# Dot products placed ahead of VectorE's waits for projections in a two-layer decoder trunk

**Trace summary.** The page is one execution under the profiler, slowest core; times in us unless marked ns, Lnnn a source line. Parts: engine busy times, 40 slices in busy tenths (PEclk is TensorE's granted clock), DMA queues, the critical chain, the costliest instruction groups (busy, mean ns, idle before and its releaser), DMA issues.

```text
span 2034.3 us, 20696 instructions
## 1 busy us (share of the span) xinstructions
PE 1119.8 (55%) x7409; PEld 663.0 (33%) x7409; DVE 1057.5 (52%) x2929; ACT 276.7 (14%) x761; POOL 1018.6 (50%) x1133
## 2 busy tenths in 40 slices
PE   4988518665885466562686547545198430003454
PEld 3657305543451155451352126333045100000110
DVE  1646896576174067569228053587717328882000
ACT  3121002342110013420110011331001000000000
POOL 2601444433456645236255663344646566665664
PEclk8989557786997777765798767775599665556868
DMA  9847989967999999789999999859999899999998
GB/s 350 293 164 261 409 333 341 397 218 272 358 405 386 370 344 381 262 316 400 351 391 408 368 371 348 316 202 352 371 346 393 331 354 401 373 373 344 360 363 309
DMA packets 199176, 696.14 MB, mean 342 GB/s; under 512 B 23958, under 2 KB 23974, under 8 KB 199074
## 3 DMA queue, kind: packets, MB, share of 16 engines
q0 software_dynamic: 148080, 538.24, 69.4%
q1 hardware_dynamic: 50994, 156.58, 20.8%
HBM read 693.70 MB, written 1.05 MB: 342 GB/s over the span
## 4 chain that ended last, share of the span: by engine, by line
PE 34%; DVE 24%; issue 19%; DMA 7%; POOL 6%; another core or an unknown queue 6%; ACT 4%; SPq 0%; DVEq 0%; ACTq 0%; POOLq 0%
DVE rows L1242 11%; PE ps L727 7%; PE ps L702 6%; PE ps L772 5%; DMA rows<-in_peer_v,v_at 4%; POOL rows L590 4%; PE ps L753 4%; PE ps L648 3%; PE ps L675 2%; ACT diag_eq L1034 2%; PE ps L621 2%; DMA spread_c<-in_w_ada 1%; POOL rows L582 1%; PE ps L717 1%
## 5 line engine op out<-in xcount | busy, mean ns | idle before, releaser
L582 POOL DMA_INDIRECT rows<-in_peer_u,u_at x512 | 483.4, 944 | 562.3 <-DVE dots L1242 342.5
L1242 DVE CUSTOM_DVE_ANT_0 rows<-rows,ps 128x1024 f32<-128x1024 f32 x512 | 593.0, 1218 | 203.9 <-DMA rows<-in_peer_u,u_at 177.3
L590 POOL DMA_INDIRECT rows<-in_peer_v,v_at x512 | 487.2, 952 | 381.6 <-PE ps L772 211.6
L772 PE MATMUL ps<-rows,spread_c 128*32 128x512 f32 x2048 | 343.0, 799 | 226.5 <-DMA rows<-in_peer_v,v_at 184.6
L772 PEld LDWEIGHTS ps<-rows,spread_c 128*32 128x32 f32 x2048 | 74.1, 131 | 463.2 <-issue 459.1
L727 PE MATMUL ps<-hT,wring 128*128 128x128 f32 x1248 | 164.7, 293 | 26.3 <-issue 26.2
L753 PE MATMUL ps<-diag_eq,hc 128*128 128x128 f32 x744 | 117.0, 326 | 108.9 <-ACT diag_eq L1034 69.0
L727 PEld LDWEIGHTS ps<-hT,wring 128*128 128x128 f32 x1248 | 157.7, 208 | 51.7 <-issue 51.5
L753 PEld LDWEIGHTS ps<-diag_eq,hc 128*128 128x128 f32 x744 | 110.6, 237 | 118.2 <-ACT diag_eq L1034 73.5
L702 PE MATMUL ps<-wring,hT 128*128 128x512 f32 x288 | 136.6, 628 | 5.1 <-issue 3.4
L621 PE MATMUL ps<-ident,coef 128*128 128x128 f32 x4 | 1.6, 402 | 232.6 <-issue 228.7
(11 more groups left out here) (221 smaller groups left out, 1185.2 us busy)
## 6 DMA issues: line engine op xcount, KB each, us to landing
wring<-in_w_in SPq DMA_DIRECT2D x43, 1024.0 KB
wring<-in_w_ada SPq DMA_DIRECT2D x37, 1024.0 KB
wring<-in_peer_wq SPq DMA_DIRECT2D x32, 1024.0 KB
wring<-in_w_out SPq DMA_DIRECT2D x13, 1024.0 KB
rows<-in_peer_u,u_at POOLq DMA_INDIRECT x512
rows<-in_peer_v,v_at POOLq DMA_INDIRECT x512
rows<-in_w_ada SPq DMA_DIRECT2D x6, 1024.0 KB, 14.8
spread_c<-in_w_ada SPq DMA_DIRECT2D x5, 1024.0 KB, 6.5
```

The source lines that it names most:

```text
L582: pool.indirect_dma_start(row(n), None, u_rows, bass.IndirectOffsetOnAxis(ap=u_at[:, p % 2, k:k + 1], axis=0)).then_inc(row_landed[n % SLO ...
L590: pool.indirect_dma_start(row(n), None, v_rows, bass.IndirectOffsetOnAxis(ap=v_at[:, p % 2, tok:tok + 1], axis=0)).then_inc(row_landed[n % ...
L772: ins = pe.matmul(ps[32 * g:32 * g + 32, YB + q, :], spread_c[:, g, a, :], row(n)[:, q * 512:q * 512 + 512], start=a == 0, stop=a == 31)
L1242: dve.tensor_tensor_reduce(out=row(n), in0=row(n), in1=h2_shown, scale=1.0, scalar=0.0, op0=ALU.mult, op1=ALU.add, accum_out=dots[:, k:k + ...
```

**Starting point.**

| what | value |
|---|---|
| median of 3 runs | 2037.47 us (2036.26 to 2039.05) |
| the profiled execution | 2036.11 us, span in the trace 2034.3 us |
| busy: TensorE / VectorE / ScalarE / GpSimd | 1119.8 / 1057.5 / 276.7 / 1018.6 us |
| DMA | 696.14 MB, 342 GB/s over the span |
| one dot product (line 1242), 512 of them | 1218 ns mean, 593.0 us in all |
| one gather of `peer_u` (line 582), on GpSimd | 944 ns mean |
| chain that ended last | PE 34%, DVE 24%, issue 19%, DMA 7%, POOL 6% |

**Reference program.**

```python
for l in range(DEPTH):                       # DEPTH = 2
    sh1, sc1, g1, sh2, sc2, g2 = split(silu(c) @ w_ada[l] + b_ada[l])
    h = rms_norm(x) * (1 + sc1) + sh1
    q, k, v, qi, ki, wi, cu = split(h @ w_in[l])
    # q, k: per-head rms norm and rotation; qi, ki: rotation, ki with layer norm
    # score = sum_h wi_h relu(qi_h . ki); the 64 best causal keys stay
    attn = softmax(q k^T over the kept keys) @ v
    conv = silu(layer_norm(conv31(a * sigmoid(g))))        # cu = a | g
    x = x + g1 * (concat(rms(attn), rms(conv)) @ w_out[l])
    h2 = rms_norm(x) * (1 + sc2) + sh2
    e, gate = 16 best of two sets of 128 sub-keys, for each of 8 heads
    act = gelu(einsum('td,thkd->thk', h2, peer_u[e]))      # the dot products
    x = x + g2 * einsum('thk,thkd->td', gate * act, peer_v[e])
```

**Patch.** Five counts in VectorE's order in `first(p)` are changed. They act in parts 2 to 4 only, since part 1 has no earlier part whose dot products could be done.

```diff
@@ -1330,9 +1330,9 @@
                 if p:
-                    more_dots(16)
+                    more_dots(26)
                     glu()
-                    more_dots(14)
+                    more_dots(20)
@@ -1351,7 +1351,7 @@
                 seq_(dve.tensor_copy(pjh[:, 25, :], pjh[:, 24, :]), idx_ready)
-                more_dots(20)
+                more_dots(30)
@@ -1367,13 +1367,13 @@
                 seq_(rotate(t, 0, 16), qk_ready)
-                more_dots(14)
+                more_dots(6)
 
                 if p:
                     index_scores(l, t)
                     more_dots(2)
                     select(t)
-                    more_dots(11)
+                    more_dots(5)
```

**Predicted.** In the first half of parts 2 to 4 VectorE was taken to wait for TensorE and ScalarE's projections. Gross gain 48 us less 21 us of DMA delay gave net 27 us, so 2010 us, range 1985 to 2038.

**Effect.** Slower: a run takes 0.87% more time than it did.

The changed kernel took 2054.41 us (median of 10 runs, 2048.44 to 2066.35) against 2037.53 us for the kernel before (2032.81 to 2042.37): ratio 1.0087, 95% interval 1.0065 to 1.0108, that is 16.9 us slower.

The account below looks back on a forecast made before the run.

Parts of the forecast that it names:

- Less than the idle time each falls into, so by VectorE's order alone they cost nothing: Ahead of the gate, index-key and q/k waits: 10, 6 and 10 added dots, 11.4, 6.9 and 11.4 us, are free.
- The cost as a matter of DMA bandwidth: In parts 2 to 4, added gathers share DMA, so weights and projections come some 7 us late per part, 21 us in all.
- 13.6 MB less 5 MB of spare and 6.8 MB in the ring: Per part, 26 rows (13.6 MB) pulled forward, against about 5 MB of spare DMA and 6.8 MB lent by the 13-row ring.
- 8 fewer dots bring nothing: Behind the last wait, removing 8 dots gains nothing, as index scores already wait for the relu, 4.52 us in part 3.
- The gross gain of 48 us: Gain expected over parts 2 to 4 before the DMA cost: 14 + 14 + 20 = 48 us.
- the forecast's terms (14, 14 and 20 us): 14 from part 2's earlier logits, 14 from logits in parts 3 and 4, 20 from fewer dots after their attention.
- The strongest way to the other side: Gathers take the weights' bandwidth, each q/k projection 18 us late: 54 us lost against 48, 2044 us; slower given 0.20.

**Why the prediction was wrong.**

The forecast was 2010 us, 27 us faster; the kernel took 2054.41 us against 2037.53 us, 16.9 us slower (ratio 1.0087, interval 1.0065 to 1.0108), outside the range of 1985 to 2038 us.

**Main cause.** While GpSimd issues its indirect gathers of `peer_u` rows, TensorE falls to single matmuls of 0.37 us with up to 2.45 us between them, and ScalarE, which feeds TensorE in the q/k stage, stands still for up to 33.87 us at a time. Every dot product put ahead of a projection's wait frees a ring slot and starts one more gather, at 1.242 us each, while that projection is being made. With 26 more the q and k projections came 32.1, 34.0 and 33.2 us later in parts 2, 3 and 4; 26 × 1.242 us is 32.3 us. With a plain DMA of the same size in place of each of these gathers in parts 3 and 4, on the same queue, the stalls of both engines were gone at the same 409 GB/s, and the gate projection ran through in 17.4 us.

**"Less than the idle time each falls into, so by VectorE's order alone they cost nothing": this step failed.** The forecast took the dots put ahead of the three waits as free. It read VectorE's idle time ahead of the three waits (17.41, 10.68 and 20.48 us in part 3) as room. After the change these waits were 18.65, 11.25 and 21.99 us. The idle time was not room: in it the ring is full, the gathers stand still, and TensorE moves. More dots pushed it back whole. In the run with plain DMAs the ten dots added ahead of the gate wait did cost nothing there: it was passed 36.2 us after the start of the half, against 36.6 us before and 49.2 us in the changed kernel.

**The cost as a matter of DMA bandwidth: wrong mechanism and wrong size.** The forecast let projections come 7 us late per part because gathers and weights share the DMA engines; measured, 33 us. The 7 us does not follow from its own terms either: 13.6 MB less 5 MB of spare and 6.8 MB in the ring is 1.8 MB, 4.5 us at 399 GB/s. With half-width gathers, which cut the traffic in the stalls from 409 to 189 GB/s, the changed order still brought q and k 32.3 to 33.4 us later and still took 17 us more (2027.63 against 2010.67 us, one execution each). Bandwidth is not free: with plain DMAs VectorE's dots waited 28.1 us for their tiles in part 3, and the q/k wait was passed after 126.1 us, where the same order with GpSimd filling the tiles took 93.0 us. But with the gathers in place it was not what set the delay.

**"8 fewer dots bring nothing", behind the q/k wait, since the index scores already wait for the relu: wrong as to the wait.** In part 3 the index scores started 21.3 us after the q/k wait instead of 29.3 us, and 19.5 us with the two lowered counts alone. The relu came earlier as well: in part 3 ScalarE, which makes it, stood still ahead of it for 14.5 us before and for 6.0 us with the lowered counts alone. In the total those lowered counts brought no difference; from the q/k wait to the coefficients that run took 1.7, 4.5 and 7.3 us longer.

**The gross gain of 48 us was too low.** The stretches from the q/k wait to the coefficients became shorter by 17.3, 24.0 and 27.4 us, 68.7 us in all. The raised counts bring this: with them alone it was 16.8, 28.8 and 27.9 us. How it divides among the forecast's terms (14, 14 and 20 us) was not measured. It could not make up for the 99.4 us lost ahead of the waits. The difference is 30.7 us in the profiled pair, whose spans differ by 26.4 us; the medians differ by 16.9 us.

**Which half of the change.** The three raised counts alone made the kernel slower by a ratio of 1.0062 (1.0037 to 1.0087); the two lowered counts alone showed no difference (1.0018, 0.9989 to 1.0047).

**The strongest way to the other side had the right direction**, q and k so late that the loss passes the gain, but it too blamed bandwidth, put the delay at 18 us per part and was given 0.20. That its 2044 us lies near the measured time is in part luck: its loss (54 us) and its gain (48 us) were both too small. The trace of before had the sign: in the gate projection of part 3 TensorE's records come singly from 735.1 us on, with "issue" between them, while gathers run, and 78 come in one go once the gathers have ended.

**What to carry to other kernels.**

Idle time ahead of a wait is room only if the engine waited for does not need that same pause; look at what that engine does in it, and at what the work put there would start on a third engine. Where "issue" gaps of a microsecond or more lie between single matmuls, or "remote" gaps of ten and more ahead of ScalarE's work, lay them beside the timeline of indirect gathers and count gathers, not bytes. In this kernel tiles brought by a plain DMA did not hold TensorE up beside a dense stretch, and tiles fetched by an indirect gather did.

**What the runs showed of the hardware.**

- A GpSimd indirect gather of 128 rows starts every 1.24 us with 4 KB rows and every 1.25 us with 2 KB rows (0.94 to 0.95 us busy and 0.30 us between). While gathers follow one another, TensorE falls after a while to one matmul record every 1.4 to 2.8 us, at 189 and at 409 GB/s, and ScalarE stands still for up to 33.87 us; VectorE's dots go on, one every 1.14 us. With plain DMAs from GpSimd's queue at 409 GB/s, or with GpSimd filling tiles, neither engine is held up.
- TensorE does not crawl from the first gather on: in part 3 after, the gathers began at 739.6 us and the projection ran at full pace until about 754 us. What TensorE and ScalarE wait for is not shown by these traces. One candidate is their instructions: the Trainium skill, "Runtime: NRT & Kernel Launch", section "Instruction fetch mechanics", says that each engine's instructions are refilled in 16 KiB blocks through a DMA queue of its own, mostly hidden. The block size agrees with the page of the profile (59 packets, 0.97 MB on one of the two instruction queues, 16.4 KB each). But the times of these packets in the trace of the changed kernel speak against a late block. In part 3 one moved at 761.6 us, in 1.1 us, and TensorE's single matmuls went on until 776.2 us. While ScalarE stood still, from 836.5 to 870.3 us, the two queues moved a packet each, at 836.7 and 838.0 us (0.3 and 1.1 us), and then none until 886.8 us. The cause stays open.
- The Trainium skill, "DMA: Bandwidth & Descriptors", section "Issuing engines are not separate DMA queues", says that transfers of all issuing engines run on the same 16 DMA engines and interleave. The run with plain DMAs agrees: at 404 and 407 GB/s TensorE waited for weights for 6.3 and 6.6 us in the attention halves of parts 3 and 4, up to 3.6 us at a time, and VectorE's dots for their tiles for 28.1 and 26.8 us. This is the cost that the forecast had in mind. How much of it the changed order adds was not measured, as the order of before was not run with plain DMAs.
